# Conv layer of a two-layer trunk: splits moved between output tiles, fewer weight chunks around the shifted copies, an eleventh weight place

### What is the reference?

```python
def reference(x, ...):                       # x: (1, 512, 1024) float32
    # layer 0: Conformer convolution, then MLP
    h = rms_norm(x, norm_g)
    a, gate = split(h @ w_in + b_in, 2)      # w_in: 1024 x 2048
    u = a * sigmoid(gate)
    u = causal_depthwise_conv(u, dw) + dw_b  # 31 taps
    u = silu(layer_norm(u, ln_g, ln_b))
    x = x + u @ w_out + b_out                # 1024 x 1024
    x = x + square(relu(rms_norm(x) @ w_up)) @ w_down      # 1024 x 4096 x 1024
    # layer 1: sliding-window attention (16 heads, 2 kv heads, sinks, relative bias), then MLP
    x = x + swa_sink_attention(x, ...)
    x = x + square(relu(rms_norm(x) @ w_up1)) @ w_down1
    return x
```

### Which lines change?

Four things move. The constants are divided: ones come from a memset, the mask parts (254 columns) are loaded behind the tap columns, the four turning matrices (512 columns) after the copies of the last tile. Before the conv loop SyncE issues chunks up to 3 in place of 5, and then 7 in place of 9 behind the copies. GpSimd builds one diagonal ahead of the first mask in place of two. The first three splits of the MLP go between the output projection's tiles, and eleven matmuls whose result nobody reads follow the layer norm's last sum. The bias rows now take the place of the tap columns, which are dead by then, and an eleventh raw place uses the memory.

```diff
-RAW_RING = 10
+RAW_RING = 11
...
-N_CONST = 5 * P + QUARTER + WU
+N_CONST = 4 * P + QUARTER + WU
...
-FIRST_CHUNKS = 6
-BEHIND_STACK = (2, 1, 2, 1, 1, 1, 0, 1)
+FIRST_CHUNKS = 4
+BEHIND_STACK = (1, 1, 1, 1, 1, 1, 0, 1)
+FILL_NORM = 11
...
+        CON = sb("consts", [P, N_CONST])
         DW = sb("tap_columns", [P, N_DW])
-        CON = sb("consts", [P, N_CONST])
...
+        after_taps = base[0]
+        base[0] = after_taps - 2 * WIDE
         BQ = sb("b_q_rows", [P, WIDE // 2])
+        assert base[0] == after_taps
+        ONES = sb("ones", [P, P])[:]
...
-            sp.dma_start(CON[:], consts).then_inc(consts_landed, 16)
...
             chunk(1)
             sp.dma_start(DW[:], dw_rows).then_inc(taps_landed, 16)
+            sp.dma_start(CON[:, 4 * P:N_CONST], consts[:, 4 * P:N_CONST]).then_inc(consts_landed, 16)
...
                     chunk(c)
                     c += 1
+            sp.dma_start(CON[:, 0:4 * P], consts[:, 0:4 * P]).then_inc(turns_landed, 16)
...
-                    pe.wait_ge(consts_landed, 16)
+                    pe.wait_ge(ones_ready, 1)
...
             pe.matmul(PS[7][:, 0:W], ONES, SQ[:, KT - 1, 0:W], start=False, stop=True).then_inc(var_mm, 1)
+
+            for _ in range(FILL_NORM):
+                pe.matmul(PS[4][:, 0:W], ONES, SQ[:, KT - 1, 0:W], start=True, stop=True)
...
+            pe.wait_ge(turns_landed, 16)
             pe.wait_ge(half_sum, HT)
...
-            deviation_square(4)
-            hi_of_chunk(C_UP0)
-            deviation_square(5)
-            deviation_square(6)
-            hi_of_chunk(C_UP0 + 1)
-            deviation_square(7)
+            for e in range(LN_FIRST, KT):
+                deviation_square(e)
...
-            hi_of_chunk(C_UP0 + 2)
...
             for k in range(KT):
+                if k in (2, 4, 6):
+                    hi_of_chunk(C_UP0 + k // 2 - 1)
                 act.wait_ge(x_done, k + 1)
...
+            dve.memset(ONES, 1.0).then_inc(ones_ready, 1)
...
-            lo_of_chunk(C_UP0)
-            lo_of_chunk(C_UP0 + 1)
...
-                if k == KT // 2:
-                    lo_of_chunk(C_UP0 + 2)
+                if k in (3, 5, 7):
+                    lo_of_chunk(C_UP0 + (k - 3) // 2)
...
             diagonals(0)
-            diagonals(1)
...
-                if 1 <= m < KT - 1:
+                if m < KT - 1:
                     diagonals(m + 1)
```

More of the change, by code:

```diff
@@ L172, in build @@
         PAR = sb("params", [P, N_PAR])
+        CON = sb("consts", [P, N_CONST])
         DW = sb("tap_columns", [P, N_DW])
-        CON = sb("consts", [P, N_CONST])
-        ONES, IDENT, HEAD_ONES, TOK_ONES, TURN = (CON[:, n * P:(n + 1) * P] for n in range(5))
-        QUARTER_MASK = CON[:, 5 * P:5 * P + QUARTER]
-        U_MASK = CON[:, 5 * P + QUARTER:N_CONST]
+        after_taps = base[0]
+        base[0] = after_taps - 2 * WIDE
         BQ = sb("b_q_rows", [P, WIDE // 2])
+        assert base[0] == after_taps
+        ONES = sb("ones", [P, P])[:]
+        IDENT, HEAD_ONES, TOK_ONES, TURN = (CON[:, n * P:(n + 1) * P] for n in range(4))
+        QUARTER_MASK = CON[:, 4 * P:4 * P + QUARTER]
+        U_MASK = CON[:, 4 * P + QUARTER:N_CONST]
         KEY_MASK = sb("key_mask", [P, W])
@@ L252, in build @@
                                                                  sem("taps_landed"), sem("bias_landed"))
+        turns_landed, ones_ready = sem("turns_landed"), sem("ones_ready")
         w_landed = [sem(f"w_landed{s}") for s in range(N_PLACES)]
@@ L1198 @@
     token = np.arange(P) % OWN
-    fixed = [np.ones((P, P)), np.eye(P), head[:, None] == head[None, :], token[:, None] == token[None, :],
-             (head[:, None] == head[None, :]) & (token[:, None] + token[None, :] == OWN - 1),
-             np.arange(P)[:, None] % QUARTER == np.arange(QUARTER)[None, :]]
+    early = [np.arange(P)[:, None] % QUARTER == np.arange(QUARTER)[None, :]]
+    turns = [np.eye(P), head[:, None] == head[None, :], token[:, None] == token[None, :],
+             (head[:, None] == head[None, :]) & (token[:, None] + token[None, :] == OWN - 1)]
     dist = np.arange(WINDOW)
@@ L1222 @@
         there = first - PAD + np.arange(WU) >= 0
-        consts = np.concatenate(fixed + [np.tile(there, (P, 1))], axis=1).astype(np.float32)
+        consts = np.concatenate(turns + early + [np.tile(there, (P, 1))], axis=1).astype(np.float32)
         key_mask = np.tile(keys, (P, 1)).astype(np.float32)
```

### What does the profiler show before the change?

One profiled execution on the slowest core, in us unless ns is written; L12 is line 12 of the kernel. 1 busy time (PEld: TensorE's weight loads), 2 busy tenths in 40 slices (PEclk: granted clock), 3 DMA queues, 4 the chain that ended last, 5 costly groups with the idle time before them and its releaser, 6 DMA issues.

```text
span 368.5 us, 5849 instructions; the slowest of 8 cores (364.3 to 368.5 us)
## 1 busy us (share of the span) xinstructions
PE 342.9 (93%) x2412; PEld 280.3 (76%) x2412; DVE 163.6 (44%) x274; ACT 130.4 (35%) x221; POOL 81.1 (22%) x91
## 2 busy tenths in 40 slices
PE   1995999999599999999999999999999798999995
PEld 1994888886599999999999999999973543333331
DVE  2321111111855489888987775757126700010000
ACT  3210000007733466666666454545023521411000
POOL 0044233353500168543447000101020000000000
PEclk9998999999699999999999999999999999999999
DMA  7994979564386159999998559383999999999992
GB/s 202 295 353 117 325 202 294 167 165 133 146 256 253 64 167 306 327 341 348 260 327 307 197 173 335 126 338 116 288 317 340 345 347 343 350 341 343 348 338 94
DMA packets 19371, 96.12 MB, mean 261 GB/s; under 512 B 2272, under 2 KB 7696, under 8 KB 8592
## 3 DMA queue, kind: packets, MB, share of 16 engines
q1 hardware_dynamic: 13216, 90.91, 72.8%
q10 hardware_dynamic: 6096, 4.81, 5.6%
q0 software_dynamic: 32, 0.02, 0.0%
HBM read 91.84 MB, written 0.29 MB: 250 GB/s over the span
## 4 chain that ended last, share of the span: by engine, by line
PE 80%; DMA 6%; DVE 4%; POOL 3%; ACT 2%; ACTq 1%; issue 1%; SPq 1%; DVEq 0%; POOLq 0%
PE bank L408 28%; PE bank L419 18%; PE bank L386 15%; PE bank L410 12%; PE bank L431 4%; DMA tap_columns<-in_dw_rows 4%; DMA stack<-glu 2%; POOL diag L1062 2%; ACTq L327 1%; PE bank L578 1%; PE bank L622 1%; POOL conv L1097 1%; DVE probs L1019 1%; PE bank L596 1%; ACT w_hi L658 1%
## 5 line engine op out<-in xcount | busy, mean ns | idle before, releaser
L833 DVE TENSOR_TENSOR w_lo<-w_raw,w_hi 128x1024 fp32r<-128x1024 f32 x64 | 80.3, 1282 | 24.1 <-ACT w_hi L658 24.1
L408 PE MATMUL bank<-operand,w_hi 128*128 128x384 f32 x256 | 73.8, 362 | 0.0
L408 PE MATMUL bank<-hidden,w_hi 128*128 128x384 f32 x256 | 73.5, 360 | 0.0
L658 ACT ACTIVATE w_hi<-w_raw 128x2048 fp32r<-128x2048 f32 x32 | 61.1, 1910 | 17.3 <-PE bank L410 17.3
L410 PE MATMUL bank<-hidden,w_lo 128*128 128x192 f32 x256 | 64.3, 251 | 0.0
L410 PE MATMUL bank<-operand,w_lo 128*128 128x192 f32 x256 | 63.9, 250 | 0.0
L410 PEld LDWEIGHTS bank<-hidden,w_lo 128*128 128x128 f32 x256 | 49.0, 191 | 0.0
L410 PEld LDWEIGHTS bank<-operand,w_lo 128*128 128x128 f32 x256 | 48.8, 191 | 0.0
L408 PEld LDWEIGHTS bank<-hidden,w_hi 128*128 128x128 f32 x256 | 48.1, 188 | 0.0
L408 PEld LDWEIGHTS bank<-operand,w_hi 128*128 128x128 f32 x256 | 48.0, 187 | 0.0
L1112 POOL TENSOR_TENSOR hidden<-relu_squared,hidden 128x192 fp32r<-128x192 f32 x32 | 32.8, 1036 | 63.2 <-ACT hidden L715 63.2
(11 more groups left out here) (180 smaller groups left out, 361.6 us busy)
## 6 DMA issues: line engine op xcount, KB each, us to landing
w_raw<-in_w_all SPq DMA_DIRECT2D x63, 1024.0 KB, 9.6
w_raw_in_lo<-in_w_all SPq DMA_DIRECT2D x9, 1024.0 KB, 17.7
w_raw_in_hi<-in_w_all SPq DMA_DIRECT2D x8, 1024.0 KB, 16.1
w_raw_in_residual<-in_w_all SPq DMA_DIRECT2D x4, 1024.0 KB, 27.0
stack<-glu ACTq DMA_DIRECT2D x32, 110.0 KB, 4.6
w_raw_in_hi<-in_w_all SPq DMA_DIRECT2D x2, 512.0 KB, 8.1
residual<-in_x_t SPq DMA_DIRECT2D x2, 444.0 KB, 6.2
squares<-bias_scratch ACTq DMA_DIRECT2D x2, 384.0 KB, 7.8
```

The lines of the kernel that those rows point to most:

```text
L408: pe.matmul(bank[:, 0:2 * W], wh[:, kk, js], operand.rearrange("p h t -> p (h t)"), start=start, stop=False)
L658: act.activation(hi_of(c)[:], raw(c)[:], ACT.Copy).then_inc(w_hi_done, 1)
L833: ins = dve.tensor_tensor(out=lo_of(c)[:, cols], in0=raw(c)[:, cols], in1=hi_of(c)[:, cols].bitcast(F32), op=ALU.subtract)
```

### How fast was the old version?

| what | value |
|---|---|
| median, lowest, highest of 3 runs | 370.98, 370.12, 393.79 us |
| the profiled execution: its time, its span | 370.32 us, 368.5 us |
| spans of the eight cores | 364.3 to 368.5 us |
| busy share: TensorE, VectorE, ScalarE, GpSimd | 93%, 44%, 35%, 22% |
| TensorE's waits up to 130 us | 7.8 us for the first chunk, 4.3 us for the stack, 4.2 us for the activated conv, 0.5 us for the square sums |
| consts (447 KB): issue to landing | 11.5 us |
| tap columns (128 KB): issued, landed | 4.35, 19.26 us |
| gate of tile 0 computed by ScalarE, its mask by GpSimd | 19.79 to 20.27, 23.12 to 23.78 us |
| last LayerNorm matmul ends, output projection begins | 92.64, 96.82 us |

### Faster or slower?

New time over old: 0.9828, so faster.

The kernel with the change takes 364.22 us (median of 4 runs, 363.95 to 364.84), the kernel before 370.99 us: a ratio of 0.9828, 95% interval 0.9805 to 0.985. That is 6.4 us faster by the ratio (6.8 by the medians), where 9.4 us were forecast. The spans of the cores fell from 364.3-368.5 us to 359.8-362.3 us.

The account below looks back on a forecast made before the run. TensorE was taken to bound the conv stage, losing time only where idle. Start 5.9, normalization 0.9 and output projection 2.6 us sum to 9.4 us, so 361.6 us, range 359.0 to 366.0.

Parts of the forecast that it names:

- the clock at the output projection: Output projection: eleven filling matmuls keep the clock at 1.00, so 5.2 us at half clock become 2.6; gain 2.6 us.
- The start: Start of the conv stage: 4.35 us of TensorE idle time removed and 1.55 us less for taps 0; together 5.9 us.
- the stack wait of one core: Between projection 2 (done 29.73 us) and taps 0 (34.08): TensorE's 4.35 us of idle time would go.
- taps 0 at a fallen clock: Taps behind the removed idle time: 2.74 us in place of 4.29, as the clock no longer falls; 1.55 us.
- the earlier mask: First gate mask on GpSimd: about 2.9 us earlier with one diagonal, 447 KB fewer ahead of the tap columns, two chunks fewer.
- the copies landed at 30.7 us, not by 28: Shifted copies at the start: estimated landed by 28 us, before TensorE asks for them.
- The layer norm: Normalization: without a 1.90 us chunk split ahead of the squares on ScalarE, the mean comes about 0.9 us earlier.
- The moved splits: Output projection and MLP: splits fit between tiles of 2.95 us, the up projection first asks for chunk 0 alone; no loss.
- two ways to end near 375 us: Outset of the MLP or output tiles: late chunks or delaying splits would end near 375 us; slower given 0.03.
- Chunks that arrive late at the outset of the MLP: Outset of the MLP: chunks held back until copies land arrive late, TensorE waits; near 375 us, slower given 0.03.
- Splits that delay the output tiles: Output projection: the moved splits delay its output tiles; near 375 us, slower given 0.03.
- the eleventh place in the ring of raw chunks: Transfers at the end: saturated, but their releases shift along, and this place gives one chunk of slack.

Follow-up runs that it names:

- the last two runs: The kernel with the change, once with constants and diagonals as before (377.69 us, ratio 0.9922), once with the third split alone behind the last output tile (378.97 us, 0.9983).

### Why was the prediction right in direction and 3 us too large?

Main cause. The kernel is 6.4 us faster (364.22 us, ratio 0.9828) first of all because fewer 1 MB chunks are under way when the shifted copies of tile 0 are. With the old numbers of chunks alone put back the kernel took 370.67 us against 372.47 us for the kernel before on that chip, ratio 0.9922. By the ratios 3.5 us of the 6.4 are gone (0.0094 of 371 us); by the traces it is 4.5 us, as the stretch from the first matmul to the taps of tile 1 went from 30.3 us back to 34.8 in the median of the cores. TensorE again waited 1.0 to 4.6 us for stacks. With the constants and diagonals put back and the small numbers kept, no core waited for a stack. The second cause is the clock at the output projection, about 2.4 us.
The Trainium skill, page "DMA: Bandwidth & Descriptors", section "Issuing engines are not separate DMA queues", says that transfers started by different engines run on the same 16 DMA engines and interleave. The trace agrees: the copies are issued by ScalarE and the chunks by SyncE, and the last copy took 8.01 us beside the chunks.

The forecast was 361.6 us with a range of 359.0 to 366.0. The time lies inside, but it gave 0.70 to a gain of over 2%, and the gain is 1.7%. Most steps had the right mechanism; one reason and one cost were wrong, and part of the shortfall is chance.

The start, forecast at 5.9 us, was the mis-sized term. It measured 5.0 us on the core it was read from and 4.1 us in the median of the eight cores (first matmul to taps of tile 1, 34.4 us before and 30.3 after). On that one core what was missing is a new wait of 1.0 us for the copies of tile 1. On most of the others both parts of the term were smaller. The forecast took the stack wait of one core, 4.3 us; six of the other seven waited only 1.9 to 3.0 us. It also took 1.5 us for taps 0 at a fallen clock; on the three cores that had waited 1.9 to 2.4 us those taps took 2.81 us already, at full clock.

The first chunk, which the forecast left out, cost the slowest core 1.6 us: TensorE began at 9.39 us and not at 7.76. No run ties this to the change. The cores differ in when their first chunk lands, 7.7 to 10.7 us before the change, 8.6 to 10.2 after, 7.6 to 11.6 over all the profiles. The core that set the end before the change happened to start early: the two cores that started first, at 7.8 us, had the longest stack waits, 4.3 and 4.0 us. With these waits gone a late start is no longer partly made up by a shorter one; this is read from the waits and was not tried.

The reason given for the earlier mask, one diagonal in place of two, did not hold. The mask did come 2.9 us earlier on the core that was read, counted from the first matmul. But with both diagonals ahead of it it was as early, since they ended at 19.34 us and the gate at 21.12; that kernel took 364.58 us, ratio 0.9769. And before the change five of the eight cores had their mask within 0.4 us of the gate and waited 1.9 to 2.7 us for the stack all the same. The constants taken from ahead of the tap columns did bring the first diagonal forward, from 8.2 to 7.0 us behind the first matmul. But with both diagonals and all constants back in front, the mask came up to 2.0 us after its gate and still no core waited for a stack. What the forecast missed is what the moved diagonal meets: it now runs beside the gated value on VectorE, which took 2.08 us in place of 0.45. So the copies landed at 30.7 us, not by 28 (1.6 us of this is the later first matmul, 1.1 us is not), half a microsecond before TensorE asked, and those of tile 1 came 1.0 us late on the slowest core.
The Trainium skill, page "SBUF — State Buffer", section "Who interferes with whom", says that a VectorE instruction with two SBUF inputs contends with a GpSimd instruction that reads SBUF, and that the order of issue decides which of the two is held up. The trace agrees: the gated value reads two SBUF tiles, started 0.08 us behind the diagonal and took 1.63 us more, and the diagonal kept its 1.91 us.

The clock at the output projection, forecast at 2.6 us from eleven filling matmuls: right. With them the projection's matmuls took 21.04 us on each core; with them alone left out, 22.7 to 23.9 us, at a granted 0.50 (1.2 GHz) behind a pause of 4.5 us. The kernel's time without them, 366.65 us or ratio 0.9839, has too wide an interval (0.9798 to 0.9879) to show it alone.
The Trainium skill, page "TensorE: Matmul & The Clock Gate", Part 1, says that the array's clock is halved or full by how busy it has lately been; the trace agrees, since the filling matmuls compute nothing that is used and only keep the engine busy.

The layer norm, forecast to end 0.9 us earlier without a chunk split ahead of its squares: right in kind, 1.2 us on the slowest core and 0.6 us on the median core. Of the 1.2 us, 0.4 us was a pause ahead of the taps of tile 7 that this core had before the change and others had not. With the old places of the splits the projection started 0.6 us later on every core.

The moved splits, forecast to cost nothing at the MLP: wrong, and it cost 0.95 us. The forecast compared a split with the time of one tile, 2.95 us, and did not line up the last one. That 2.95 us was the mean of a projection that began at half clock; with the clock kept up two tiles take 5.26 us, while each split, with the operands of two tiles woven in on ScalarE and VectorE, took 5.94 us, so every split fell further behind. The third low part then runs on VectorE from 114.30 to 116.65 us, while the last tile is done at 113.28; its residual and operand wait behind it, and so does TensorE, 0.7 us by its wait and 0.95 us by the time from MLP to attention (148.15 against 147.20 us on every core). With the old places of the splits beside the old numbers of chunks, the 147.20 us came back. Moving the third split alone behind the last tile was inconclusive, as the clock on that chip was too low for the wait to appear at all.

The forecast named two ways to end near 375 us. Chunks that arrive late at the outset of the MLP did not come true: TensorE waits there for VectorE and for no transfer. Splits that delay the output tiles did, but for 0.95 us only. Nor did the transfers of the last stages hold it up: from the attention's first matmul to the end of the span it is 101.2 us before and after. What the eleventh place in the ring of raw chunks does for that was not tried by itself.

In sum, forecast -9.4 us; on the slowest core -5.0 (start), -1.2 (layer norm), -2.55 (clock), +0.95 (splits), +1.6 (first chunk, by chance as far as is known) = -6.2 us.

### What carries over to other kernels?

Small transfers on which the busiest engine waits belong in a stretch without large ones: hold chunks back until the copies are in, if the ring can bear it, rather than merely issue the copies sooner. Read a wait on all cores before counting it: here the largest ones belonged to the cores that had started first, and the median core gave back less. When work moves between engines, compare its pace with the tiles as they will be after the change, line up its last piece with what stands behind it in that engine's order, and look at what it now runs beside.

### What was not expected of the hardware?

One VectorE instruction grew from 0.45 to 2.08 us when a GpSimd instruction of 1.91 us had started 0.08 us ahead of it, and with that GpSimd instruction moved away it took 0.45 us again.

The chips differed in clock: where the result was measured no core fell below 0.997 of the full clock in the mean with the change, while on the chip of the last two runs TensorE was granted 0.81 in windows in which it was busy all the time, and the quickest run of the kernel before took 377.58 us there, against 370.12 us.
The Trainium skill, page "TensorE: Matmul & The Clock Gate", Part 1, names a peak-current limiter that takes a whole die to 13/16 of the clock. The 0.81 agrees with that figure, but no run here shows the cause, and it was not the whole die: in one execution cores 2 and 3 were granted 0.81 from 24 to 36 us while cores 0 and 1 of the same die stood at 1.00 from 14 to 80 us. Eight busy cores met it on one chip and not where the other kernels ran.
